# Startup transfers in another order, gate banks copied before a weight cast, and first stores that wait, in an encoder layer on one core

## The chip, the cores and the metric

The kernel runs on one core of one Trainium2 chip. The number is the device time in microseconds of one launch. The kernel before takes 2870.53 us (median of three runs, 2870.37 to 2874.61). Profiles show one execution each, with times counted from the start of its span.

## The reference, cut to what matters

One encoder layer is applied to two sequences of 1024 tokens with 1024 channels, in float32. Stripped to its data flow:

```
h    = rms_norm(x) @ w_in              -> q, k, v, z, xbc, dt
attn = neighbourhood attention, 8 heads of 64, 16 rows x 64 columns of tokens,
       window 8 rows x 16 columns, learned bias rpb per head and offset
ssd  = two scans (forward, backward) over chunks of 128 tokens, 16 heads,
       of silu(conv5(xbc)) with steps softplus(dt); times silu(z); rms_norm
x    = x + rms_norm(concat(rms_norm(attn), ssd) @ w_out)
f    = (gelu(conv3(h2 @ w_gate)) * (h2 @ w_up)) @ w_down,  h2 = rms_norm(x)
y    = x + rms_norm(f)
```

## The kernel before, in words

Each of the five engine programs (SP, PE, ACT, DVE, POOL) is written out by hand in one fixed order; semaphores alone tie them together. The two sequences are done one after the other, s = 0 and s = 1.

**Weights.** A matmul in float32 is made of three in the rounded format: high part times high, high times low, low times high. Weights come in units of 128 x 512. For each unit SP loads 256 KB into one of four slots of `raw` (L589), ACT casts it to `whi` (L1250), DVE takes the difference into `wlo` (L1772) and signals `lo_split`, and PE waits for `lo_split` and then runs the unit's matmuls and signals `weights_used`. `whi` and `wlo` have three slots, so the cast of unit u waits until unit u-3 is used. `split_to(n)` in ACT's and DVE's program does units up to n. The input projection runs through L671 to L673 (12 matmuls of 512 columns per unit and half, 24 where both halves of the tokens are done), the token-major projections of v and z through L701 to L703, the output projection through L1042 to L1044.

**Startup.** SP loads the eight tiles of x and the first weights. PE transposes x (L735) and starts the projection with the units of blocks 0 and 1, first half of the tokens, then second half: these are units 0 to 5. Meanwhile POOL prepares constants in DRAM, in this order. It writes a padded copy of the bias table (L2472, L2475). After two weight units are used it stores zeros into `sums_by_head` (L2479, eight stores) and `less_by_group` (L2481, four stores) and two selector tables into `heads_of_rows` (L2483, L2484). These 14 transfers count up `fixed_saved`; the text calls them the fixed tables. Then come eight transfers from DRAM to DRAM that shift the bias rows (L2486), a wait for them, one load of the result to SBUF (L2489), and 16 masking operations (L2493, L2496), and more stores and loads that build the attention tables. All of POOL's transfers go through one queue, q0. DVE waits for `fixed_saved` to reach 14 transfers right after the splits of units 0 to 5 and before that of unit 6, because the sources of these stores are scratch tiles that are written again:

```
                if s == 0:
                    dve.wait_ge(S["fixed_saved"], 16 * 14)
                split_to(uend(j_in(DT_BLOCK)) + 1)
```

**Attention.** A loop over 64 steps `st` handles one block of queries per step: scores on PE (L818), bias and maximum on DVE (L1987, L1991), exponential on ACT (L1421), scaling on DVE (L2003), transposes and the product with v on PE (L832, L845), copies on ACT (L1429, L1378). Between them PE runs projection units as filler (`with_unit`). From st = 32 the filler is the projection of z in four groups of eight units. At st = 40, 48 and 56 a group is complete and ACT copies its four banks out of G (`copy_z`, two copies L1389, banks 2 and 3 first). The next group's first matmuls (L701) need the first copy. In these steps ACT's program has `split_to` and then `copy_z`. ACT's exponential of the same step comes behind both, and DVE's bias addition comes behind its own `split_to`.

**Output projection and x1.** The last groups of the output projection hold tokens in tiles 4 to 7. Tile i's row of the new x (`x1`) is added by DVE (L2171, signal `x1_ready`), and POOL stores it to `x_by_token` (L2718), tiles 4, 5, 6, 7, 0, 1, 2, 3. POOL waits for the first two stores before it goes on to the third, DVE waits for them later, before it writes over their rows. PE waits for the last two units, 22 and 23 of the last group, together, as both go into the banks of tile 6 and then of tile 7.

Of the kernel before, what the change touches and what calls it, by code (L numbers as in the profile page):

```python
# [13 lines left out]
HEADS, DH = 8, 64  # L14
PAIRS = HEADS // 2
# [55 lines left out]
J_OUT = len(JOBS)  # L71
# [4 lines left out]
J_AHEAD = len(JOBS)  # L76
# [9 lines left out]
def j_in(b):  # L86

    return b + 2 if b < X_BLOCK else J_X + b - X_BLOCK
# [10 lines left out]
UNIT_CHUNKS, UNITS_TO, RAW_OF, RAW_TO, RELEASE = [], [0], [], [0], []  # L99
# [33 lines left out]
def uend(job):  # L133

    return UNITS_TO[job + 1]
# [4 lines left out]
H, H_LO, XBC, Q, K = 0, 8, 16, 28, 32  # L140
# [31 lines left out]
def ahead(st):  # L172

    return UNITS_TO[j_in(X_BLOCK + 4)] + (st // 2 + 2 if st < 32 else st - 16 + (2 if st % 8 == 1 else 3))
# [52 lines left out]
def encoder(nc, x, w_in, w_tok, w_out, w_gu, w_down, params, skip, rpb, gains, y):  # L227
# [3 lines left out]
    with ctx:  # L231
# [3 lines left out]
        def sem(name):  # L235
            return ctx.enter_context(nc.semaphore(name))
# [26 lines left out]
        arena, arena_r = Arena([f for f, _ in regions]), Arena([r for _, r in regions])  # L263
# [38 lines left out]
        def t(i, n=T, o=0):  # L302
            return tmp[:, at(i) + o:at(i) + o + n]
# [234 lines left out]
        pad_dram = nc.dram_tensor("padded_bias", (HEADS * 15, 127), F, kind="Internal").ap()  # L538
        sw_dram = nc.dram_tensor("sums_of_down", (HALF_K, 2, P, D), F, kind="Internal").ap()
        f_dram = nc.dram_tensor("f_by_chunk", (F_KEPT, P, T), F, kind="Internal").ap()  # L540
        bias_dram = nc.dram_tensor("bias_tables", (PAIRS, P, 960), F, kind="Internal").ap()
# [6 lines left out]
        S = {n: sem(n) for n in names.split()}  # L548
# [665 lines left out]
        def _(act):  # L1214
# [17 lines left out]
            for s in range(SEQS):  # L1232
                def nth(name, k):

                    return s * PER[name] + k
# [3 lines left out]
                def split_to(n):  # L1239

                    while units[0] < min(n, UNITS_W):
                        u, r = units[0], RAW_OF[units[0]]
                        if r is not None:
                            act.wait_ge(w_in_sem[r % RAW_SLOTS], (s * LOADS[r % RAW_SLOTS] + r // RAW_SLOTS + 1) * 16)
                        else:
                            p, o = divmod(u - UNITS_TO[J_SEVEN], 7)
                            act.wait_ge(S["s_ready"], nth("s_ready", 4 * p + (0, 2, 1, 3, 0, 0, 4)[o]))
                        act.wait_ge(S["weights_used"], nth("weights_used", max(0, u - SPLIT_SLOTS + 1)))
                        w = slice(0, UNIT_CHUNKS[u] * P)
                        nc.scalar.copy(whi[:, u % SPLIT_SLOTS, w], weights_of(u)).then_inc(S["hi_split"], 1)  # L1250
                        units[0] += 1
# [130 lines left out]
                def copy_z(m, ps=range(2)):  # L1382

                    act.wait_ge(S["weights_used"], nth("weights_used", uend(J_Z + m)))
                    for p in ps:
                        if m == 0:
                            act.wait_ge(S["conv_done"], nth("conv_done", 11 + p))
                        act.wait_ge(S[f"z_saved{p}"], nth(f"z_saved{p}", 16 * m))
                        nc.scalar.mul(t(2 + p, T, 2), spans((p1, p0)[p]), 0.5).then_inc(S["z_copied"], 1)  # L1389
# [22 lines left out]
                m.then_inc(S["coef_exp"], 1)  # L1412

                for st in range(UNITS + 1):
                    split_to(min(ahead(st), UNITS_TO[J_OUT]))
                    if st >= 40 and st % 8 == 0 and st < UNITS:
                        copy_z((st - 40) // 8)
                    if st < UNITS:
                        act.wait_ge(S["s_biased"], nth("s_biased", st + 1))
                        p_ = pbuf[:, st % 2, 0:key_count(st)]  # L1420
                        nc.scalar.activation(p_, p_, ACT.Exp, bias=nmx[:, st % 2:st % 2 + 1],  # L1421
                                             accum_out=rsum[:, st % 2:st % 2 + 1]).then_inc(S["p_exp"], 1)
                    if 1 <= st <= UNITS:
                        u = st - 1
                        act.wait_ge(S["pt_done"], nth("pt_done", u + 1))
                        act.wait_ge(S["o_done"], nth("o_done", max(0, u - 1)))
                        _, cb, rb = unit_of(u)
                        w, n = 4 * KEY_COLS[cb][1], -(-KEY_ROWS[rb][1] // 4) * P
                        nc.scalar.copy(ptbuf[0:w, u % 2, 0:n], A[0:w, 2, 0:n]).then_inc(S["pt_out"], 1)  # L1429
                    if 2 <= st:  # L1430
                        rows_out(st - 2)
                    if st % 4 == 0 and st <= 32:
                        copy_x(3 + st // 4)
                    if st % 4 == 0 and 4 <= st <= 36:
                        tanh_x(st // 4 + 2)
                    if st >= 40 and st % 8 in (1, 3):
                        q = 2 * ((st - 40) // 8) + st % 8 // 2
                        act.wait_ge(S["z_copied"], nth("z_copied", q + 1))
                        tanh_half(12 + q, t(2 + q % 2, T, 2))
# [140 lines left out]
                for v in range(4, UNITS_TO[J_AHEAD] - UNITS_TO[J_OUT]):  # L1580
# [20 lines left out]
                    if v in (51, 52, 54, 55):  # L1601
                        n = 2 * (51, 52, 54, 55).index(v)
# [849 lines left out]
        def _(pool):  # L2452
            n = [0]
# [20 lines left out]
            pool.wait_ge(S["table_read"], 32)  # L2474
            pool.dma_start(pad_dram[:, 48:79], rpb).then_inc(S["table_read"], 16)  # L2475
            pool.wait_ge(S["table_read"], 48)
            pool.wait_ge(S["weights_used"], 2)
            for c in range(TT):
                pool.dma_start(sums_dram[:, c, :, :].rearrange("p h n -> p (h n)"), t(3)[0:64]).then_inc(S["fixed_saved"], 16)  # L2479
            for c in range(0, TT, 2):  # L2480
# [1 line left out]
            pool.wait_ge(S["fixed_made"], 1)  # L2482
            pool.dma_start(fixed_dram[:, 0:T], t(1)[0:64]).then_inc(S["fixed_saved"], 16)  # L2483
            pool.dma_start(fixed_dram[:, T:T + HALF], t(2, HALF)[0:64]).then_inc(S["fixed_saved"], 16)  # L2484
            for h in range(HEADS):
                pool.dma_start(bass.AP(bias_dram.tensor, h * 64 * 960, [[64, 15], [960, 64], [1, 64]]),  # L2486
                               bass.AP(pad_dram.tensor, h * 15 * 127 + 63, [[127, 15], [-1, 64], [1, 64]])).then_inc(S["table_read"], 16)
            pool.wait_ge(S["table_read"], 48 + 16 * HEADS)
            pool.dma_start(arena[:, K:K + PAIRS, 0:960], bias_dram.rearrange("a p n -> p a n")).then_inc(S["table_read"], 16)  # L2489
            pool.wait_ge(S["table_read"], 48 + 16 * HEADS + 16)  # L2490
            for h in range(HEADS):
                v = arena[(h % 2) * 64:(h % 2) * 64 + 64, K + h // 2, 0:960].rearrange("p (a n) -> p a n", a=15)
# [56 lines left out]
            for s in range(SEQS):  # L2549
                def nth(name, k):  # L2550

                    return s * PER[name] + k
# [144 lines left out]
                def load_residual(i):  # L2697

                    pool.dma_start(x1_row(i), x[s, i * P:(i + 1) * P, :]).then_inc(S["x_res3" if i % 4 == 3 else f"x1_in{i % 4}"], 16)
# [12 lines left out]
                settled()  # L2712
                for i in range(4, TT):
                    load_residual(i)
                for n, i in enumerate((4, 5, 6, 7, 0, 1, 2, 3)):
                    pool.wait_ge(S["x1_ready"], nth("x1_ready", i + 1))
                    settled()
                    pool.dma_start(x1_dram[i * P:(i + 1) * P, :], x1_row(i)).then_inc(S["x1_saved"], 16)  # L2718
                    if n == 1:
                        pool.wait_ge(S["x1_saved"], nth("x1_saved", 32))  # L2720
                    if n == 3:
                        pool.wait_ge(S["x1_saved"], nth("x1_saved", 64))
# [131 lines left out]
```

## Time and profile before

| | |
|---|---|
| median of three runs | 2870.53 us |
| the profiled execution | 2868.67 us, span 2867.0 us |
| PE busy | 2781.1 us (97%) |
| DVE, ACT, POOL busy | 2007.4, 1285.8, 595.6 us |
| PE's share of the chain that ended last | 78% |
| TensorE clock granted, mean | 0.994 |

PE is busy nearly all the time, so what counts is where it is not: 86 us in all, of which 15.4 us are the wait for the first x. A stall of PE anywhere moves all that follows, unless something later waits for another engine anyway. The profiled execution is 1.86 us below the median.

### The profile page before, as it was taken

The numbers are of one execution on the slowest core, as the hardware profiler recorded it, in microseconds if no ns is written. First come the engines' busy times: TensorE is split into PE (matmuls) and PEld (weight loads), VectorE is DVE, ScalarE is ACT, GpSimd is POOL, SyncE is SP. The second block draws the span as 40 slices with busy tenths as digits, with TensorE's granted clock in tenths as the row PEclk, the third lists the DMA queues.
The fourth block names the chain that finished last, engine by engine and source line by source line (L and its number), as shares of the span: only waits on it lengthen the run. The fifth ranks groups of instructions, "written<-read, shape, count | busy, mean of one in ns | idle before, by whom it ended". The sixth has DMA issues, their size and how long they took to land.

```text
span 2867.0 us, 36494 instructions
## 1 busy us (share of the span) xinstructions
PE 2781.1 (97%) x12752; PEld 2209.2 (77%) x12752; DVE 2007.4 (70%) x3128; ACT 1285.8 (45%) x2561; POOL 595.6 (21%) x845
## 2 busy tenths in 40 slices
PE   7999999999999999999999999999999999999997
PEld 5778777668787778888878787876677788888886
DVE  3657754884789987775747577458767777778656
ACT  4324555355643323344543255553666433333444
POOL 3723222560014430000100322227400000000001
PEclk9999999999999999999999999999999999999999
DMA  7452232314545541253532412332345222114334
GB/s 226 114 167 65 60 113 85 120 52 160 183 144 181 183 150 55 65 177 118 197 109 70 134 61 68 115 93 95 115 128 191 70 89 81 59 59 151 103 122 143
DMA packets 151253, 334.83 MB, mean 117 GB/s; under 512 B 22353, under 2 KB 25073, under 8 KB 151072
## 3 DMA queue, kind: packets, MB, share of 16 engines
q1 hardware_dynamic: 114864, 206.73, 22.6%
q0 software_dynamic: 36208, 125.77, 13.4%
q8 instruction: 103, 1.69, 0.2%
q14 instruction: 78, 0.64, 0.1%
HBM read 264.51 MB, written 69.90 MB: 117 GB/s over the span
## 4 chain that ended last, share of the span: by engine, by line
PE 78%; DVE 12%; issue 4%; ACT 4%; DMA 1%; POOL 1%; DVEq 0%; SPq 0%; ACTq 0%; POOLq 0%
PE A L1124 4%; PE A L1125 4%; PE A L1126 4%; PE G L1124 4%; PE A L1178 4%; PE A L1176 4%; PE A L1177 4%; PE G L1125 4%; PE G L1126 4%; PE G L671 4%; PE G L672 4%; PE G L673 4%; PE G L701 3%; PE G L702 3%; PE G L703 3%
## 5 line engine op out<-in xcount | busy, mean ns | idle before, releaser
L1772 DVE TENSOR_TENSOR wlo<-raw,whi 128x512 fp32r<-128x512 f32 x626 | 439.5, 708 | 466.6 <-ACT whi L1250 458.0
L1250 ACT CAST whi<-raw 128x512 fp32r<-128x512 f32 x630 | 383.4, 620 | 435.9 <-PE A L1178 151.6
L671 PE MATMUL G<-arena_rounded,whi 128*128 128x512 f32 x768 | 318.9, 415 | 10.8 <-DVE wlo L1772 8.0
L673 PE MATMUL G<-arena_rounded,wlo 128*128 128x512 f32 x768 | 304.3, 396 | 0.0
L672 PE MATMUL G<-arena_rounded,whi 128*128 128x512 f32 x768 | 304.2, 396 | 0.0
L1124 PE MATMUL G<-arena_rounded,whi 128*128 128x512 f32 x560 | 222.0, 396 | 0.6 <-DVE wlo L1772 0.4
L1124 PE MATMUL A<-arena_rounded,whi 128*128 128x512 f32 x560 | 221.8, 396 | 0.5 <-DVE wlo L1772 0.4
L1126 PE MATMUL A<-arena_rounded,wlo 128*128 128x512 f32 x560 | 221.5, 396 | 0.0
L1126 PE MATMUL G<-arena_rounded,wlo 128*128 128x512 f32 x560 | 221.5, 396 | 0.0
L1125 PE MATMUL G<-arena_rounded,whi 128*128 128x512 f32 x560 | 221.5, 395 | 0.0
L1125 PE MATMUL A<-arena_rounded,whi 128*128 128x512 f32 x560 | 221.4, 395 | 0.0
L1176 PE MATMUL A<-whi,arena_rounded 128*128 128x512 f32 x528 | 208.7, 395 | 0.0
L1178 PE MATMUL A<-whi,arena_rounded 128*128 128x512 f32 x528 | 208.6, 395 | 0.0
L1177 PE MATMUL A<-wlo,arena_rounded 128*128 128x512 f32 x528 | 208.6, 395 | 0.0
L1250 ACT CAST whi<-small 128x512 fp32r<-128x512 f32 x160 | 98.3, 621 | 228.8 <-DVE small L2273 118.3
L671 PEld LDWEIGHTS G<-arena_rounded,whi 128*128 128x128 f32 x768 | 144.9, 189 | 49.5 <-DVE wlo L1772 10.1
L673 PEld LDWEIGHTS G<-arena_rounded,wlo 128*128 128x128 f32 x768 | 144.7, 188 | 34.8
L672 PEld LDWEIGHTS G<-arena_rounded,whi 128*128 128x128 f32 x768 | 145.0, 189 | 33.7
L1421 ACT ACTIVATE small<-small,nmx 128x192 f32<-128x192 f32 (+3 forms) x128 | 66.4, 519 | 200.4 <-DVE nmx L1991 200.4
L701 PE MATMUL G<-whi,arena_rounded 128*128 128x512 f32 x320 | 138.2, 432 | 5.5 <-ACT small L1389 4.7
L1772 DVE TENSOR_TENSOR wlo<-small,whi 128x512 fp32r<-128x512 f32 x160 | 116.2, 726 | 21.1 <-ACT whi L1250 17.4
L1124 PEld LDWEIGHTS G<-arena_rounded,whi 128*128 128x128 f32 x560 | 105.2, 188 | 28.4 <-issue 1.4
(361 smaller groups left out, 6161.8 us busy)
## 6 DMA issues: line engine op xcount, KB each, us to landing
raw<-w_gu_tiles SPq DMA_DIRECT2D x184, 256.0 KB, 3.3
raw<-w_out_rows SPq DMA_DIRECT2D x144, 256.0 KB, 2.8
raw<-w_tok_tiles SPq DMA_DIRECT2D x96, 256.0 KB, 2.7
raw<-w_in_tiles SPq DMA_DIRECT2D x92, 256.0 KB, 2.8
raw<-sums_of_down SPq DMA_DIRECT2D x88, 256.0 KB, 2.6
raw<-w_down_rows SPq DMA_DIRECT2D x66, 256.0 KB, 2.8
f_by_chunk<-small POOLq DMA_DIRECT2D x24, 512.0 KB, 4.5
arena<-w_down_rows POOLq DMA_DIRECT2D x22, 512.0 KB, 6.6
```

What stands on the lines that cost most here:

```text
L671: nc.tensor.matmul(out, whi[:, u % SPLIT_SLOTS, w], hi, start=first, stop=False)
L672: nc.tensor.matmul(out, whi[:, u % SPLIT_SLOTS, w], lo, start=False, stop=False)
L673: return nc.tensor.matmul(out, wlo[:, u % SPLIT_SLOTS, w], hi, start=False, stop=last)
L701: nc.tensor.matmul(bank(i), h_hi(k, half)[:, cs], w_hi, start=k == 0, stop=False)
L1124: nc.tensor.matmul(bank, w_hi, hi(kk), start=kk == 0 and not onto, stop=False, skip_group_check=True)
L1125: nc.tensor.matmul(bank, w_hi, lo(kk), start=False, stop=False, skip_group_check=True)
L1126: m = nc.tensor.matmul(bank, w_lo, hi(kk), start=False, stop=kk == UC - 1, skip_group_check=True)
L1176: nc.tensor.matmul(out, ring(n, 0)[:, cs], w_hi, start=i == 0 and not onto, stop=False, skip_group_check=True)
L1177: nc.tensor.matmul(out, ring(n, 0)[:, cs], w_lo, start=False, stop=False, skip_group_check=True)
L1178: return nc.tensor.matmul(out, ring(n, 1)[:, cs], w_hi, start=False, stop=i == HALF_K - 1, skip_group_check=True)
L1250: nc.scalar.copy(whi[:, u % SPLIT_SLOTS, w], weights_of(u)).then_inc(S["hi_split"], 1)
L1772: tt(wlo[:, u % SPLIT_SLOTS, w], weights_of(u), whi[:, u % SPLIT_SLOTS, w].bitcast(F), ALU.subtract).then_inc(S["lo_split"], 1)
```

## The change

There are three edits. POOL's startup now waits for one used weight unit, not for two; it issues the eight bias transfers and their load to SBUF first, and the 14 transfers of the fixed tables behind that load. ACT's steps 40, 48 and 56 have `copy_z` ahead of `split_to`. And POOL's first store of an x1 tile waits in addition until all but the last two units of the output projection are used.

```
-                    split_to(min(ahead(st), UNITS_TO[J_OUT]))
                     if st >= 40 and st % 8 == 0 and st < UNITS:
                         copy_z((st - 40) // 8)
+                    split_to(min(ahead(st), UNITS_TO[J_OUT]))
...
-            pool.wait_ge(S["weights_used"], 2)
+            pool.wait_ge(S["weights_used"], 1)
+            for h in range(HEADS):
+                pool.dma_start(bass.AP(bias_dram.tensor, h * 64 * 960, [[64, 15], [960, 64], [1, 64]]),
+                               bass.AP(pad_dram.tensor, h * 15 * 127 + 63, [[127, 15], [-1, 64], [1, 64]])).then_inc(S["table_read"], 16)
+            pool.wait_ge(S["table_read"], 48 + 16 * HEADS)
+            pool.dma_start(arena[:, K:K + PAIRS, 0:960], bias_dram.rearrange("a p n -> p a n")).then_inc(S["table_read"], 16)
             for c in range(TT):
                 pool.dma_start(sums_dram[:, c, :, :].rearrange("p h n -> p (h n)"), t(3)[0:64]).then_inc(S["fixed_saved"], 16)
...
             pool.dma_start(fixed_dram[:, T:T + HALF], t(2, HALF)[0:64]).then_inc(S["fixed_saved"], 16)
-            for h in range(HEADS):
-                pool.dma_start(bass.AP(bias_dram.tensor, h * 64 * 960, [[64, 15], [960, 64], [1, 64]]),
-                               bass.AP(pad_dram.tensor, h * 15 * 127 + 63, [[127, 15], [-1, 64], [1, 64]])).then_inc(S["table_read"], 16)
-            pool.wait_ge(S["table_read"], 48 + 16 * HEADS)
-            pool.dma_start(arena[:, K:K + PAIRS, 0:960], bias_dram.rearrange("a p n -> p a n")).then_inc(S["table_read"], 16)
...
+                pool.wait_ge(S["weights_used"], nth("weights_used", UNITS_TO[J_AHEAD] - 2))
                 for n, i in enumerate((4, 5, 6, 7, 0, 1, 2, 3)):
                     pool.wait_ge(S["x1_ready"], nth("x1_ready", i + 1))
```

POOL's queue at the startup stood like this before, with the line, the operation and the semaphores it waits for:

```order
L2475 DMA padded_bias<-rpb 120x31 [waits table_read]
L2479 DMA sums_by_head<-small 64x1024 [waits weights_used,table_read]
L2479 DMA sums_by_head<-small 64x1024 x7
L2481 DMA less_by_group<-small 64x1024 x4
L2483 DMA heads_of_rows<-small 64x1024 [waits fixed_made]
L2484 DMA heads_of_rows<-small 64x512
L2486 DMA bias_tables<-padded_bias 15x64x64 x8
L2489 DMA arena<-bias_tables 128x4x960 [waits table_read]
L2493 AFFINE_SELECT arena<-arena 64x15x48 [waits table_read]
```

The same place in the changed kernel:

```order
L2475 DMA padded_bias<-rpb 120x31 [waits table_read]
L2479 DMA bias_tables<-padded_bias 15x64x64 [waits weights_used,table_read]
L2479 DMA bias_tables<-padded_bias 15x64x64 x7
L2482 DMA arena<-bias_tables 128x4x960 [waits table_read]
L2484 DMA sums_by_head<-small 64x1024 x8
L2486 DMA less_by_group<-small 64x1024 x4
L2488 DMA heads_of_rows<-small 64x1024 [waits fixed_made]
L2489 DMA heads_of_rows<-small 64x512
L2493 AFFINE_SELECT arena<-arena 64x15x48 [waits table_read]
```

The fixed tables now stand behind the bias transfers, behind the wait for their landing, and behind the 1920 KB load in the queue. DVE's order and PE's order are the same in both kernels, so DVE's wait for `fixed_saved` stands where it stood.

On ACT the first of the six steps (s = 0, st = 40) moves like this:

```order
 L1378 COPY arena<-A 64x4x16
-L1250 CAST whi<-raw 128x512 [waits weights_used,w_in0]
 L1389 ACTIVATE small<-G 128x1024 [waits z_saved0,conv_done,weights_used]
 L1389 ACTIVATE small<-G 128x1024 [waits z_saved1,conv_done]
+L1250 CAST whi<-raw 128x512 [waits weights_used,w_in0]
 L1421 ACTIVATE small,rsum<-small,nmx 128x256 [waits s_biased]
```

The cast goes behind the two copies and stays ahead of the exponential.

## Rows read from the trace of the kernel before

**Rows 1.** The chain of waits at startup: start us, us, what.

```profile
27.38 4.89 POOL sums_by_head L2479 x8
...
34.92 13.51 DMA heads_of_rows<-small
48.45 0.70 DVE wlo L1772
```

**Rows 2.** PE's timeline, units 0, 1 and 6: start, us, operation, idle before.

```profile
23.63 0.40 PE L673 MATMUL G<-arena_rounded,wlo 128*128 128x512 f32 x1
...
26.43 0.40 PE L673 MATMUL G<-arena_rounded,wlo 128*128 128x512 f32 x1
...
49.20 0.79 PE L671 MATMUL G<-arena_rounded,whi 128*128 128x512 f32 x1 [4.57 <-DVE wlo L1772]
```

**Rows 3.** POOL's timeline, the bias transfers and their load.

```profile
35.47 6.52 POOL L2486 DMA_DIRECT2D bias_tables<-padded_bias  x8
58.30 0.81 POOL L2489 DMA_DIRECT2D arena<-bias_tables  x1 [16.31 <-DMA bias_tables<-padded_bias]
```

**Rows 4.** DMA issues up to 400 us: count, KB each, median us to landing.

```profile
sums_by_head<-small POOLq DMA_DIRECT2D x8, 256.0 KB, 6.0
bias_tables<-padded_bias POOLq DMA_DIRECT2D x8, 240.0 KB, 14.4
arena<-bias_tables POOLq DMA_DIRECT2D x1, 1920.0 KB, 8.6
less_by_group<-small POOLq DMA_DIRECT2D x4, 256.0 KB, 10.7
```

**Rows 5.** The landing times of L2479 alone.

```profile
DMA to landing us min/median/max: 3.1/6.0/8.9
```

**Rows 6.** Windows: us, engines' busy us, PEclk, DMA share, GB/s.

```profile
30.00:44.60 14.60, 13.46 (x68) 10.01 (x68) 7.21 (x12) 6.91 (x12) 11.98 (x19) 1.00 0.96 215
49.20:54.00 4.80, 4.80 (x12) 3.83 (x13) 1.24 (x2) 0.62 (x1) 0.00 (x0) 0.56 1.04 303
62.00:64.00 2.00, 2.00 (x10) 1.63 (x9) 0.66 (x1) 0.62 (x1) 0.00 (x0) 1.00 1.05 438
```

**Rows 7.** Waits of PE in the whole span: total us, times, longest us.

```profile
PE G L701 <- ACT small L1389: 4.7, 6, 0.8
PE A L1042 <- DVE wlo L1772: 3.2, 4, 1.9
```

**Rows 8.** Timeline of all engines around the copy at st = 40.

```profile
391.62 0.62 ACT L1250 CAST whi<-raw 128x512 fp32r<-128x512 f32 x1
391.75 0.91 PE L845 MATMUL A<-small 128*128 128x128 f32 x6
392.27 1.94 ACT L1389 ACTIVATE small<-G 128x1024 f32<-128x1024 f32 x2
393.44 0.47 PE L701 MATMUL G<-whi,arena_rounded 128*128 128x512 f32 x1 [0.79 <-ACT small L1389]
394.93 0.35 DVE L2003 TENSOR_SCALAR small<-small,rinv 128x256 f32<-128x256 f32 x1
399.71 0.38 PE L832 MATMUL A<-ident,small 128*128 128x128 f32 x2
```

**Rows 9.** Timelines of POOL, ACT and PE, end of the output projection, both sequences.

```profile
768.24 0.54 POOL L2718 DMA_DIRECT2D x_by_token<-arena  x1 [5.03 <-DVE arena L2171]
773.84 0.62 ACT L1250 CAST whi<-raw 128x512 fp32r<-128x512 f32 x1 [2.45 <-DMA raw<-w_out_rows]
775.32 0.47 PE L1042 MATMUL A<-whi,arena_rounded 128*128 128x512 f32 x1 [1.85 <-DVE wlo L1772]
783.05 0.53 POOL L2718 DMA_DIRECT2D x_by_token<-small  x1 [14.28 <-DVE small L2171]
...
2189.65 0.47 PE L1042 MATMUL A<-whi,arena_rounded 128*128 128x512 f32 x1 [0.38 <-DVE wlo L1772]
```

**Rows 10.** The landing times of all transfers of `x_by_token`.

```profile
DMA to landing us min/median/max: 2.9/4.6/9.2
```

## The prediction, on record before the changed kernel ran

> **What bounds the kernel now.** I read the page's busy times first: PE is busy 97% of the span, so the change can only act through PE's idle time, its clock, or a new stall. Next I read the chain of waits over the first 100 us [rows 1]. It runs through POOL's issue of the eight zero stores, the landing of `heads_of_rows` at 48.45 us and DVE's split L1772 of unit 6. PE goes on at 49.20, after 4.57 us of idle time [rows 2]. So the end of the fixed tables already lies on the path. Then I read POOL's timeline and the issues there [rows 3, 4], the windows for the load of the DMA engines and the clock [rows 6], and for the other two edits PE's waits in the whole span [rows 7] and the timelines where they fall [rows 8, 9]. The sum is made against the profiled execution, 2868.67 us, and carried to the median, which is 1.86 us above it.
>
> **First edit, startup.** Each step is dated on the old time axis.
>
> 1. Start. POOL began at 27.38 [rows 1], 0.55 after the end of unit 1's last matmul, 26.43 + 0.40 = 26.83 [rows 2]. Unit 0's last matmul ends at 23.63 + 0.40 = 24.03, so POOL now starts at 24.6.
> 2. Bias transfers. Their issue takes 6.52 us [rows 3] and ends at 31.1. Before, they drained in 58.30 - 48.45 = 9.85 us behind a full queue, with weight loads between. Now the DMA engines are free, so the issue paces them. A transfer of like size landed 3.1 us after its issue at best [rows 5]: the last is issued 0.8 before 31.1, so the earliest end is 33.4. At the worst they drain in the old 9.85 us after the start of POOL's queue plus some 2.5 us, 37. I take 33.7, near the fast end, as nothing else is in the queue.
> 3. The load, issued at 34.0, landed in 8.6 us before [rows 4]. Its queue time is not shown. Its 1920 KB (1.97 MB) would take 9.1 us at the 215 GB/s of one window and 4.5 at the 438 of another, in which it was itself in flight [rows 6]. I take 5.7, nearer its own window. If it overlapped the stores completely, it would cost only its issue, 0.81 [rows 3].
> 4. Fixed tables. From first issue to release of DVE they took 48.45 - 27.38 = 21.1 us for 8 x 256 + 4 x 256 + 384 = 3456 KB [rows 1, 4]. Issuing took about 8 us, so it is the DMA engines that set this: they were 96% busy from 30.0 to 44.6 and moved 215 GB/s [rows 6]. The same bytes from the same tiles will take the same time. The end is 34.0 + 5.7 + 21.1 = 60.8, and I take 60.5, as the queue no longer starts empty. The bounds are 34.0 + 0.8 + 20.6 = 55.4 with full overlap, and 37 + 8.6 + 21.1 = 66.7 with nothing overlapped.
>
> DVE cannot do the split of unit 6 before that. Behind this wait stand all of DVE's later splits, PE waits for them, and SP's weight loads wait for DVE's `lo_split`. PE's stall grows by 60.5 - 48.4 = 12.1 us (bounds 7.0 and 18.3). Nothing hides it: PE ran out of split units at 44.6 before and will do so again.
>
> 5. Clock. After the old stall PE ran from 49.20 to 54.00 at a granted 0.56 [rows 6], partly at the lower level, which cost 4.8 x 0.44 = 2.1 us. The new idle time is some 16.7 us, so this comes back at least as much. I add 1.0, between nothing and a second 2.1.
>
> What the early bias work can give: POOL's masking starts at about 43.5, when all 14 stores are issued and the load is home, where it was 58.30 + 8.6 = 66.9 [rows 3, 4]. What keeps PE waiting in this stretch is the fixed tables alone [rows 1, 2], so the early tables are worth nothing.
>
> **Second edit, z banks.** PE waits for the first of the two copies six times, 4.7 us in all [rows 7]. At st = 40 [rows 8], PE's last attention matmuls end at 392.65, the cast stands at 391.62, and the copies follow at 392.27. With the copies first, the first one runs from 391.62 to 392.64 and PE goes on 0.15 later at 392.79, not at 393.44. That is 0.65 us six times, 3.9 us. The cost is that the cast, DVE's split of that unit, and with it the bias addition and the exponential of the step come 1.94 us later. The scaled row came at 394.93 + 0.35 = 395.28 and moves to 397.2. PE asks for it at 399.71, or 399.06 once it is earlier: 1.8 us are left, as PE has 12 filler matmuls in between. The unit of the late cast is two steps away. So the whole 3.9 stays. Bounds: a gain of 4.7, if the wait goes altogether, and a loss of 1, if the chain of a step uses up its slack and more.
>
> **Third edit, stores.** Just before the last two output units, PE waits 1.85 us in the first sequence and 0.38 in the second [rows 9]. The releaser is DVE's split, behind a cast that itself waited 2.45 us for its weight load. Stores of 512 KB were in the DMA engines, the second issued at 768.24 [rows 9]. Without them the cast is ready as soon as a `whi` slot is free, about 772.2 against 773.84, and 0.15 us remain of PE's wait. I count 1.7 + 0.3 = 2.0 us. The delayed stores are issued when PE reaches the last two units, 773.5 and 774.1. POOL waits for both before the third store, which came at 783.05 and will come at about 781.3. With the median landing of 4.6 us they are home at 778.7, and with the largest, 9.2, at 783.3 [rows 10]. DVE's wait for them comes later still. The weight loads of the next units compete with them, but ACT is then busy with statistics, with some 2 us to spare. Bounds 2.2 and -1.
>
> **The sum.** 12.1 + 1.0 - 3.9 - 2.0 = +7.2 us. From 2868.67 that is 2875.9, and on the scale of the medians 2870.53 + 7.2 = 2877.7.
>
> **The rivals.**
>
> *Load and stores overlap, and little more.* Then the fixed tables are home at 55.4, the stall grows by 7.0, the clock costs as before, and the sum is 7.0 - 5.9 = +1.1: 2871.6. For it speaks that the load reads DRAM and the stores write it. Against it: before, with only stores in the queue, the engines were 96% busy, and a second direction found no room.
>
> *The fixed tables drain fast.* A window exists in which the same engines moved 438 GB/s [rows 6], while that load and weights were in flight. If the stores went at that rate, load and tables (5376 KB, 5.5 MB) would take 12.6 us from 35.3, and with 2 us to land (a single 256 KB took 3.1 at best [rows 5]) DVE would be free at 49.9. The stall grows by 1.5, and the sum is 1.5 - 5.9 = -4.4: 2866.1, not slower. The mechanism decides once the stores exceed about 350 GB/s. Against it: at 215 GB/s the engines were full, so each transfer was slow, and there was no room for a faster queue. The Trainium skill (DMA: Bandwidth & Descriptors, Anatomy of one DMA, SWDGE path) gives a transfer 2.0 us plus its bytes at 436 GB/s; by that rule the stores are out in about 10 us, an estimate from the page, and the first edit costs next to nothing. The trace disagrees: 3456 KB took 21.1 us [rows 1].
>
> *The bias transfers stay slow.* They move short rows, and took 9.85 us in the old trace for fewer bytes than the load. If they end at 37 and the rest is not overlapped, the fixed tables are home near 66, the stall grows by 17.5, and the sum is 17.5 + 2 - 5.9 = +13.6: 2884.1.
>
> *An edit does not do what it says.* If the last casts wait for their loads for another reason than the stores, the third edit gives 0 to 0.5, and if the second only moves PE's wait into the next step, it gives 0. Each alone moves the sum to +9 or +11: 2879.2 or 2881.6. For the third, the loads follow each other every 1.4 us in any case; against both, the rows name the releaser.
>
> **Chances.** Within 0.2% is within 5.7 us of 2870.53, about what a measurement of this kernel can tell from no change. Forecast, 2875 to 2881: 0.52, of which a quarter lies within 0.2%. Overlap, 2871.6: 0.20. Slow bias transfers, 2884: 0.10. An edit without effect, 2879 to 2882: 0.10. Fast drain, 2866: 0.08, half of it low enough to be faster by over 0.2%. Summed, with the overlap case and a quarter of the forecast as the same: slower 0.58, same 0.37, faster 0.05. The range is 2869 to 2884.5: it leaves out the fast drain and the worst of the slow transfers.
>
> **What would show it.** Right: the chain of waits at startup goes through L2482 and the new L2484 to L2489; DVE's first L1772 behind its wait stands near 60.5, PE's first L671 behind its long gap near 61.3 with some 16.7 us of idle, and the clock is low around it; PE's wait for L1389 is under 1 us over six times; its wait at L1042 before the last output units is under 0.3; the third store of x1 still follows its own row. Wrong: `heads_of_rows` landing before 55 breaks step 4, the load issued after 36 breaks step 2, and a wait of PE at L832 in steps 41, 49 or 57 breaks the second edit.

## The result, and the profile after

The changed kernel takes 2877.66 us (median of 14 runs, 2875.71 to 2883.0). The kernel before, run beside it, takes 2873.56 (14 runs, 2869.07 to 2874.74). The ratio is 1.0019, with a 95% interval from 1.0011 to 1.0026. So it is slower by 0.19%, measurably so, though by less than 0.2%. The forecast was 2877.7 us. Its profiled execution took 2876.23 us with a span of 2874.5, which is 7.5 us over the span before.

The page of the changed kernel shows first that nothing changed in PE's work: 2781.8 us busy against 2781.1. What is new is a stall of PE, with a low clock behind it, in the first slices.

```profile
PE 2781.8 (97%) x12752; PEld 2210.3 (77%) x12752; DVE 2006.9 (70%) x3128; ACT 1284.6 (45%) x2561; POOL 600.8 (21%) x845
PE   5999999899999999999999999999999999999997
PEclk8999999999999999999999999999999999999999
```

The chain of waits at startup, the answer to [rows 1] (start us, us, what):

```profile
24.37 5.93 POOL bias_tables L2479 x7
30.29 5.71 DMA bias_tables<-padded_bias
36.28 0.80 POOL arena L2482
37.08 4.27 POOL sums_by_head L2484 x8
41.35 2.10 POOL less_by_group L2486 x4
43.45 0.51 POOL heads_of_rows L2488
43.96 16.95 DMA heads_of_rows<-small
60.93 1.03 DVE wlo L1772
62.00 0.79 PE G L671
```

All of POOL's startup now lies on the path, in the order in which it is written. The bias transfers and the wait for them take 24.37 to 36.28. The load is issued, and the 14 fixed tables stand behind it. They are home at 60.93, where it was 48.45. PE's timeline (start, us, operation, idle before) shows the stall against [rows 2]. The first row is of the kernel before and opens unit 3, the second opens unit 3 and the third unit 6 in the changed kernel:

```profile
30.70 0.50 PE L671 MATMUL G<-arena_rounded,whi 128*128 128x512 f32 x1 [1.07 <-DVE wlo L1772]
31.44 0.50 PE L671 MATMUL G<-arena_rounded,whi 128*128 128x512 f32 x1 [2.07 <-DVE wlo L1772]
62.00 0.79 PE L671 MATMUL G<-arena_rounded,whi 128*128 128x512 f32 x1 [16.62 <-DVE wlo L1772]
```

The gap before unit 6 has 16.62 us of idle time, not 4.57. The one before unit 3 was 1.07 us and is 2.07 now. POOL's timeline, to be set against [rows 3]:

```profile
24.37 6.81 POOL L2479 DMA_DIRECT2D bias_tables<-padded_bias  x8 [10.43 <-PE G L673]
36.28 0.80 POOL L2482 DMA_DIRECT2D arena<-bias_tables  x1 [5.10 <-DMA bias_tables<-padded_bias]
61.70 13.48 POOL L2502 DMA_DIRECT2D bias_by_block<-arena  x24 [0.29 <-POOL arena L2496]
173.68 0.61 POOL L2582 DMA_DIRECT2D sums_by_head<-small_rounded  x1 [35.73 <-DVE small_rounded L1919]
```

The last row says what the early bias tables are worth: POOL then waits 35.73 us for DVE at L2582, where it waited 8.67 in the trace before. Nearly all of the time it has gained is spent waiting.

DMA landings, first of the bias transfers, then of the last fixed table (against [rows 5] and [rows 1]):

```profile
DMA to landing us min/median/max: 3.3/4.0/5.7
DMA to landing us min/median/max: 16.9/16.9/16.9
```

The windows (us, engines' busy us, PEclk, DMA share, GB/s) over the bias transfers, the fixed tables and the time after the stall, for [rows 6]:

```profile
24.00:34.00 10.00, 7.93 (x35) 6.08 (x34) 4.33 (x6) 3.41 (x8) 6.81 (x8) 1.00 0.79 195
37.00:60.00 23.00, 8.20 (x38) 5.61 (x36) 5.27 (x9) 6.42 (x11) 20.32 (x30) 0.79 0.94 263
64.00:66.00 2.00, 2.00 (x6) 1.52 (x5) 0.00 (x0) 0.00 (x0) 2.00 (x5) 0.50 0.97 286
```

The DMA engines are 94% busy from 37 to 60, so the tables again wait for the engines and not for POOL. After the stall the clock stands at its lower level of 1.2 GHz (0.50).

PE's waits in the whole span (total us, times, longest), for [rows 7]. L1389 is no longer among those listed:

```profile
PE G L671 <- DVE wlo L1772: 21.0, 8, 16.6
PE A L1042 <- DVE wlo L1772: 2.0, 4, 0.8
```

The step st = 40, for [rows 8], now with the copies ahead of the cast:

```profile
404.27 1.94 ACT L1389 ACTIVATE small<-G 128x1024 f32<-128x1024 f32 x2
404.39 0.91 PE L845 MATMUL A<-small 128*128 128x128 f32 x6
405.44 0.47 PE L701 MATMUL G<-whi,arena_rounded 128*128 128x512 f32 x1
406.10 0.62 ACT L1250 CAST whi<-raw 128x512 fp32r<-128x512 f32 x1
408.84 0.35 DVE L2003 TENSOR_SCALAR small<-small,rinv 128x256 f32<-128x256 f32 x1
411.70 0.38 PE L832 MATMUL A<-ident,small 128*128 128x128 f32 x2
```

PE's L701 follows its last attention matmul without a wait. The scaled row is ready at 409.19 and PE asks for it at 411.70, so 2.5 us of slack are left.

The end of the output projection, for [rows 9], first sequence, then PE's row and the third store of the second:

```profile
783.50 0.62 ACT L1250 CAST whi<-raw 128x512 fp32r<-128x512 f32 x1 [1.40 <-DMA raw<-w_out_rows]
784.81 1.55 POOL L2719 DMA_DIRECT2D x_by_token<-arena  x2 [118.23 <-PE A L1044]
784.99 0.47 PE L1042 MATMUL A<-whi,arena_rounded 128*128 128x512 f32 x1 [0.81 <-DVE wlo L1772]
792.72 0.53 POOL L2719 DMA_DIRECT2D x_by_token<-small  x1 [6.36 <-DVE small L2171]
2197.20 0.47 PE L1042 MATMUL A<-whi,arena_rounded 128*128 128x512 f32 x1 [0.19 <-DVE wlo L1772]
2205.76 0.53 POOL L2719 DMA_DIRECT2D x_by_token<-small  x1 [7.05 <-DMA x_by_token<-arena]
```

The cast still waits 1.40 us for its weight load with no store in the engines. In the second sequence POOL's third store waits for the landing of the first two and not for DVE, which costs PE nothing.

PE runs the same 12752 matmuls in the same order in both kernels, so their starts can be subtracted one by one. Between the two profiled executions PE's first matmul is 0.3 us earlier. From there the difference changes in steps: +1.0 at unit 3; +12.1 at unit 6, whose first matmul is therefore 12.8 us later (62.00 against 49.20); +0.5 by the clock behind the stall; -0.64 near 143 us; -0.65 at each of the six copies; -1.05 and -0.20 at the output projections. Those are all the steps that last, and the last matmul is 7.57 us later.

### The profile page after: what moved, and what is told of

Its sections match the earlier page's. It is cut to its first block, busy times and chain, and to the rows that moved or that the text cites. A ratio compares the mean times of both kernels' runs of the same rounds, so it can differ in the third digit from the quotient of the medians.

```text
span 2874.5 us, 36494 instructions
## 1 busy us (share of the span) xinstructions
PE 2781.8 (97%) x12752; PEld 2210.3 (77%) x12752; DVE 2006.9 (70%) x3128; ACT 1284.6 (45%) x2561; POOL 600.8 (21%) x845
## 4 chain that ended last, share of the span: by engine, by line
PE 78%; DVE 12%; issue 4%; ACT 3%; DMA 2%; POOL 1%; DVEq 0%; SPq 0%; ACTq 0%; POOLq 0%
PE A L1124 4%; PE A L1125 4%; PE A L1126 4%; PE G L1124 4%; PE A L1176 4%; PE A L1178 4%; PE A L1177 4%; PE G L1126 4%; PE G L1125 4%; PE G L671 4%; PE G L673 4%; PE G L672 4%; PE G L701 3%; PE G L702 3%; PE G L703 3%
## 5 line engine op out<-in xcount | busy, mean ns | idle before, releaser
L701 PE MATMUL G<-whi,arena_rounded 128*128 128x512 f32 x320 | 138.2, 432 | 1.6 <-ACT small L1362 0.7
L1772 DVE TENSOR_TENSOR wlo<-small,whi 128x512 fp32r<-128x512 f32 x160 | 116.2, 726 | 20.8 <-ACT whi L1250 17.1
```

What stands on the lines that cost most here:

```text
L701: nc.tensor.matmul(bank(i), h_hi(k, half)[:, cs], w_hi, start=k == 0, stop=False)
L1772: tt(wlo[:, u % SPLIT_SLOTS, w], weights_of(u), whi[:, u % SPLIT_SLOTS, w].bitcast(F), ALU.subtract).then_inc(S["lo_split"], 1)
```

## The experiments

Each median is compared with that of the kernel before on the same chip: 2869.79 us (2868.04 to 2874.85, 15 runs) for the first four, 2873.21 (2867.71 to 2876.37, 15 runs) for the next four and 2871.72 (2869.56 to 2878.29, 21 runs) for the last three. Some kernels ran once, and what is read of them is their profile. Steps are differences of PE's starts from the profiled execution before, counted from PE's first matmul. Starts of low clock are on each execution's own time axis.

### The startup edit alone, and the other two without it

`e1_startup_only` is the kernel before with the first edit, all of the POOL part of the diff. `e2_z_and_stores` has the two others.

> The kernel before with the startup edit alone (bias transfers and load first, from one used weight unit on). Theory A, that the whole loss is DVE's wait for the fixed tables: PE's first matmul of unit 6 stands near 62.0 us with 16.6 us of idle ahead, and from there to the end all is as before but later: +13 us against before, 2882 to 2884 where before is 2870. The six waits for L1389 are back with 4.7 us. Rival B, that part of the 12.8 us is given back later in the run because something else catches up: +9 or less.

Measured: 2885.99 us (2882.29 to 2889.5, 5 runs), ratio 1.0054 (1.0041 to 1.0067). The bias transfers took 7.45 us to land here, the load was issued at 38.61, and PE's unit 6 began at

```profile
63.59 0.80 PE L671 MATMUL G<-arena_rounded,whi 128*128 128x512 f32 x1 [18.51 <-DVE wlo L1772]
```

That is 14.5 us later than before, and 17.4 at the end. In between, 3.3 us came with a stretch of low clock that starts at 1944 us, and 1.7 with longer waits near 2000 and 2207 us, and 2.1 were given back elsewhere. So all 13 us that theory A expected are there, and 4 more, and rival B falls. That everything behind the stall is as before, as theory A had it, isn't so.

> The changed kernel with the old startup. Theory A: the z edit gives 0.65 us at each of six places and the stores' wait 1.1 in the first sequence and 0.2 in the second, sum -5.2 against before; PE's gap before unit 6 is the old 4.57. If the 1.07 us of the stores' edit was cut short by chance (a weight load that took 4.5 us), the first sequence gives 1.7 here and the sum is -5.8. Rival B, that the two edits gained only because the startup had moved everything: less than 2 us.

Measured: 2868.78 us (2864.52 to 2873.32, 11 runs), ratio 0.9994 (0.9985 to 1.0003). PE's starts show the whole gain, six steps of -0.65, and -1.10 and -0.20 for the stores, and yet the last matmul is only 0.2 us earlier. The rest was given back where neither edit works, in and right behind the scans. Windows of the kernel before and of this one, 600 to 700 us:

```profile
600.00:700.00 100.00, 96.39 (x479) 75.77 (x478) 63.64 (x117) 58.46 (x139) 27.43 (x24) 1.00 0.33 114
```

```profile
600.00:700.00 100.00, 98.16 (x474) 77.78 (x473) 63.54 (x117) 58.41 (x139) 28.02 (x24) 0.97 0.33 112
```

PE is busier for fewer matmuls, at a granted clock of 0.97 in place of 1.00. The stretch of low clock at 538 us of the kernel before is missing, and three others have come. Across the one from 513 us PE falls back by 3.3 us, across the one from 626 by 1.0 and across the one from 1445 by 1.4.

So the signs on PE's own starts are as forecast: the first edit loses and the other two gain. The totals don't add up, however. The first edit alone ends 17.4 us later and the other two alone 0.2 us earlier, and all three together 7.8 us later. What differs is the clock in the scans and some waits, and by its own median `e2_z_and_stores` isn't told from the kernel before.

### The wait moved to where it is needed

DVE's wait for the fixed tables stands ahead of the splits of unit 6, which do not touch the tables' sources. The first thing that writes there in program order is a copy on ACT. `e3_wait_moved` is the changed kernel with that wait moved, and `e5_old_order_wait_moved` the same with POOL's old order:

```
@@ ACT, block DT_BLOCK
+                        act.wait_ge(S["fixed_saved"], 16 * 14)
                         nc.scalar.copy(u_, psum(b)[DT_ROWS:2 * DT_ROWS])
@@ DVE
-                if s == 0:
-                    dve.wait_ge(S["fixed_saved"], 16 * 14)
                 split_to(uend(j_in(DT_BLOCK)) + 1)
```

> The changed kernel, but the wait for the fixed tables leaves DVE's program (ahead of unit 6) and stands in ACT's, ahead of the first write over their sources, the copy at the dt block (near 91 us before). Theory A, the transfers are harmless and only the place of the wait costs: no PE gap at unit 6, no low clock there, so 16.6 and 2.6 us go, and the time is 2877.7 - 19 = 2858 to 2860, faster than before by 0.4%. Rival B, the transfers themselves starve the weight loads in 42 to 60 us: PE then waits for L1772 behind late casts by 4 to 10 us, and the time is 2862 to 2870.

Measured: 2857.93 us (2856.66 to 2861.16, 5 runs), ratio 0.9958 (0.9945 to 0.997). The gap at unit 6 is gone; the gap before unit 3 stays at 2.08.

> The kernel with the z and stores edits, the old startup order, and the wait for the fixed tables moved to ACT's copy at the dt block. Against e3 it differs in the order of the startup transfers alone. Theory A, the order itself is worth nothing once no one waits for it: PE's idle at unit 6 is gone, the four DVE operations L1808 take 2.74 us and not 3.6, PE is 1.0 us earlier than in e3 from unit 3 on, 2855 to 2859, within 0.1% of e3. Rival B, the earlier tables of e3 helped something later: this kernel is slower than e3 by 2 us or more.

Measured: 2859.91 us (2857.93 to 2864.75, 5 runs), ratio 0.9961 (0.9948 to 0.9973). Its gap before unit 3 is small again, 1.19 us, and at unit 6 a short wait remains, behind a weight load that took 11.09 us to land:

```profile
30.62 0.50 PE L671 MATMUL G<-arena_rounded,whi 128*128 128x512 f32 x1 [1.19 <-DVE wlo L1773]
50.84 0.47 PE L671 MATMUL G<-arena_rounded,whi 128*128 128x512 f32 x1 [0.67 <-DVE wlo L1773]
```

At unit 6 PE is 1.1 us ahead of `e3_wait_moved`, as theory A had it, and at the end 0.3 behind. So the whole loss of the first edit hung on DVE's wait. Without it the two orders cannot be told apart, and both kernels are faster than before and after. What the moved wait gives by itself is read against the same kernel with the wait in its old place: 2859.91 us against the 2868.4 of `e8_z_and_stores_again` below, on one chip. Of these 8.5 us, PE's starts show 4.3 by 120 us. The rest is in the scans and behind them, where the stretches of low clock fall elsewhere.

### What the stall is made of

`e4_load_last` is the changed kernel with the wait for the bias transfers and the load put behind the fixed tables; the eight bias transfers stay first:

```
-            pool.wait_ge(S["table_read"], 48 + 16 * HEADS)
-            pool.dma_start(arena[:, K:K + PAIRS, 0:960], ...)
             for c in range(TT):
             ... (the 14 fixed tables)
+            pool.wait_ge(S["table_read"], 48 + 16 * HEADS)
+            pool.dma_start(arena[:, K:K + PAIRS, 0:960], ...)
```

> The changed kernel with the wait for the bias transfers and their load to SBUF put behind the 14 fixed transfers; the bias transfers stay first. Theory A, the queue q0 is first in, first out and full: the fixed tables begin when the bias transfers have drained (about 33) and take their 18 to 19 us, DVE is freed at 51 to 53, so the load and the wait ahead of it cost 8 to 10 of the 12.8 us and the bias transfers 3 to 4. Rival B, the bias transfers as such are what makes the stores slow: DVE is freed at 57 or later.

Measured (one run, 2872.23 us, span 2870.5): PE's unit 6 starts at

```profile
53.18 0.79 PE L671 MATMUL G<-arena_rounded,whi 128*128 128x512 f32 x1 [8.16 <-DVE wlo L1772]
```

That is 8.8 us earlier than in the changed kernel and 4.0 later than before. So about 9 of the 12.8 us come from the wait and the load, and 4 from eight more transfers in front. The changed kernel's own trace splits the 9: POOL waits 5.10 us for the bias transfers, and from the first store to DVE's release it takes 23.9 us with the load in front, where it took 21.1 before and 20.8 here.

`e6_both_halves` asks what sets the rate of the fixed tables. Every zero store read partitions 0 to 63 of one tile; here every second one reads 64 to 127:

```
-                pool.dma_start(sums_dram..., t(3)[0:64])...
+                pool.dma_start(sums_dram..., t(3)[64 * (c % 2):64 * (c % 2) + 64])...
-                pool.dma_start(less_dram..., t(3)[0:64])...
+                pool.dma_start(less_dram..., t(3)[64 * (c // 2 % 2):64 * (c // 2 % 2) + 64])...
```

> The changed kernel, but every second zero store takes its zeros from partitions 64 to 127 and not from 0 to 63. Theory A, the rate of the stores (196 to 215 GB/s) is set on the side of the 64 partitions they read: with both halves in use the fixed tables are home 5 to 8 us earlier, PE resumes near 55. Rival B, it is set by the engines or by DRAM: no change, 61 to 63.

Measured (one run, 2873.41 us, span 2871.7). PE's unit 6, and two windows behind the landing of the load, with the tables still in flight, first of the changed kernel and then of this one:

```profile
57.42 0.80 PE L671 MATMUL G<-arena_rounded,whi 128*128 128x512 f32 x1 [9.65 <-DVE wlo L1772]
```

```profile
45.00:60.00 15.00, 0.38 (x2) 0.00 (x0) 0.00 (x0) 1.53 (x2) 12.81 (x15) 0.68 0.96 241
46.00:56.00 10.00, 1.77 (x8) 1.10 (x6) 0.00 (x0) 1.53 (x2) 8.57 (x11) 0.74 0.91 354
```

The last fixed table landed 10.96 us after its issue, at 45.02, and not 16.95 after it. The same bytes in the same queue are home 5 us earlier, at 354 GB/s where it was 241, with the DMA engines over 90% busy and weight loads among the transfers in both. So where the zero stores read sets their rate. That it is the number of partitions, and not that all twelve read the very same rows, is the likely reading, but this run changes both.

`e7_bias_later` lets POOL start two units later, `weights_used` 3 in place of 1. It asks whether the slower DVE, and with it the gap before unit 3, comes from POOL's issues:

> The changed kernel with the bias transfers held until three weight units are used, not one. POOL then issues them from about 34.5 us, past DVE's four operations L1808 at 27 to 31. Theory A, issuing the eight bias transfers is what slows these (3.56 us where before has 2.74) and costs PE 1.0 us at unit 3: they take 2.74 again and PE's wait there is 1.07, not 2.07, while the stall at unit 6 ends 10 us later, near 72. Rival B, the slowdown is chance or comes from weight loads: 3.4 us or more stay.

Measured (one run, 2885.14 us, span 2883.4). DVE's four operations at L1808 near 28 us, in the kernel before, in the changed kernel and in this one (start, us for all four):

```profile
27.30 2.74 DVE L1808 TENSOR_SCALAR arena<-arena,stat 128x1024 f32<-128x1024 f32 x4
```

```profile
27.24 3.56 DVE L1808 TENSOR_SCALAR arena<-arena,stat 128x1024 f32<-128x1024 f32 x4
```

```profile
28.39 2.74 DVE L1808 TENSOR_SCALAR arena<-arena,stat 128x1024 f32<-128x1024 f32 x4
71.02 0.79 PE L671 MATMUL G<-arena_rounded,whi 128*128 128x512 f32 x1 [25.28 <-DVE wlo L1772]
```

With the issues out of the way each takes 0.685 us again and not 0.89, and the gap before unit 3 is 1.04. The price is at unit 6, which starts 9 us later than in the changed kernel: POOL's chain begins 7 us later, at 31.35, and it waits 8.10 us for its bias transfers rather than 5.10. It isn't any issue of POOL that slows DVE: in the kernel before, the zero stores were issued from 27.38 on, beside the same four operations, and these took 0.685 us each.

### Whether the loss in the scans is chance

`e8_z_and_stores_again` is `e2_z_and_stores` unchanged, timed and profiled a second time, and `e11_before_repeated` the kernel before.

> The same kernel as e2 once more. Its profile had PE's gains of 5.2 us at the seven places, but a low granted clock near 513 and 626 us, where before's profile has none, and its median was only 1.0 under before. Theory A, where the low stretches fall differs from one execution to the next of the same kernel: this profile has them elsewhere, and the time spreads over 2865 to 2873 again. Rival B, they belong to this kernel's timing: the same stretches at the same places, and the median is again within 2 us of before.

Measured: 2868.4 us (2866.71 to 2869.34, 11 runs), ratio 0.9985 (0.9976 to 0.9994). The stretches of low clock start at 49.6, 513.8, 626.4, 1445.6 and 1954.2 us, all within 0.5 us of where they were in the first profile. So theory A fell for this kernel. The rival's second part missed: the median is 4.8 us below the kernel before, and not within 2. This kernel took the same on both chips (2868.78 and 2868.4), and the kernel before did not (2869.79 and 2873.21), so its gain of 0.06% or 0.15% hangs on what it is compared with.

> The kernel before, unchanged, profiled once more. Theory A (the stretches of low clock belong to a kernel's timing): they start within 1 us of 46.7, 538.2 and 1954.7 us again, and the starts of PE's matmuls agree within 0.5 us all along. Theory B (they differ from one execution to the next): at least one stands elsewhere, by 10 us or more, and the difference between two profiled executions is then uncertain by some 2 us for each.

Measured (one run, 2871.66 us, span 2870.0): they start at 48.6, 540.1 and 1960.1 us. PE began 0.8 us later here. With that taken off, the first two stand 1.1 to 1.2 us later than in the first profile and the third 4.6, and the third is half as long. Neither theory holds as it was put: the first asked for 1 us, the second for 10. In this execution PE also waited 2.26 us at the last output units, where it had been 1.85, and 1.1 us more near 1990 us, and its last matmul is 3.0 us later. Even so, there are three stretches near the same places, and none of the additional ones of `e2_z_and_stores`.

### The two small edits apart

> Before with the second edit alone. Theory A (each edit's own effect is what the traces of both edits showed, and the rest is clock): the six waits of PE for the copies go, 0.65 us each, so the starts of PE's matmuls lie 3.9 us earlier after the sixth, and 0.65 us more may go near 143 us if that belongs to this edit. PE waits at L1042 as before, 3.2 us over four times. The median is 3 to 4.5 us under before (ratio 0.9984 to 0.999) if the stretches of low clock stay at the starts 46.7, 538.2 and 1954.7 us, and 0 to 2 us under before if a further stretch appears in the scans, as it did with both edits. Theory B (the two edits only work together, since the casts they move are in the same queue): the ladder shows steps of another size.

`e9_z_alone`, copies ahead of the cast and nothing else: 2869.01 us (2867.47 to 2875.24, 11 runs), ratio 0.9992 (0.9983 to 1.0001). The six steps of -0.65 are all there, and PE's waits for L1389 are gone. The last matmul is 0.9 us earlier and not 3.9. Low clock stands at 512.9, 543.6 and 625.5 us, and across these PE falls back by 4.1 us. Its windows:

```profile
500.00:600.00 100.00, 92.12 (x448) 61.98 (x447) 83.96 (x80) 38.91 (x67) 65.75 (x44) 0.95 0.32 100
600.00:700.00 100.00, 98.18 (x474) 77.92 (x473) 63.32 (x117) 58.31 (x139) 27.74 (x24) 0.97 0.33 112
```

So the stretches near 513 and 626 us come with this edit. The size of the shift alone doesn't decide it: at 620 us PE's matmuls stand 0.4 us later here than before, in the next run 0.3 us later, and there no stretch follows.

> Before with the third edit alone. Theory A: PE's wait at L1042 before the first output unit of the first sequence falls from 1.85 to about 0.8 us, the second from 0.38 to 0.2, a gain of 1.1 to 1.3 us, below what the medians can tell (ratio 0.9990 to 1.0003). Theory B (the stores also slow the loads of the units before): 2 us or more. PE's waits for L1389 stay at 4.7 us over six times.

`e10_stores_alone`, the one `wait_ge` for POOL: 2871.32 us (2868.66 to 2873.98, 11 runs), ratio 0.9996 (0.9987 to 1.0005). PE's waits at L1042 sum to 1.8 us. Those of `e9_z_alone`, which lacks this edit, sum to 2.6:

```profile
PE A L1042 <- DVE wlo L1772: 1.8, 4, 0.7
```

```profile
PE A L1042 <- DVE wlo L1772: 2.6, 4, 1.2
```

PE's wait before the last output units of the first sequence varies from execution to execution without the edit: 1.85, 1.20, 2.26 and, in `e1_startup_only`, 0.93 us. In the nine profiles with it, it is 0.65 to 0.96. So the edit is worth between nothing and 1.6 us there, some 0.8 on average. Further on, additional low clock (0.95 from 1900 to 2000 us, 0.94 from 2000 to 2060) costs 4.3, and the last matmul is 3.3 us later. The median does not tell this kernel from the one before.

## Why the prediction was right

The forecast of 2877.7 us and its mechanism, a longer stall at unit 6 against two small gains, held. Point by point:

- **What bounds.** PE is busy 97% before and after, and the end of the fixed tables was on the path and remained there. `e3_wait_moved` and `e5_old_order_wait_moved` show it: without DVE's wait the order of the transfers changes the time by nothing that can be measured.
- **Step 1, start.** POOL began at 24.37, forecast 24.6.
- **Step 2, bias transfers.** This term of the stall was 2.3 us too small: 36.0 and not 33.7. The last was issued near 30.3 and took 5.71 us, where the best landing of a zero store, 3.1 us, was taken. The worst bound, 37, was nearer, and in `e1_startup_only` it was passed. The prediction's own sign against this step came up: the load was issued after 36, at 36.28. The step that fails is that the issue paces them because nothing else is in flight. Nothing else was: the weight loads before had landed at 21.5 us, and the next was issued at 31.42. The eight transfers by themselves kept the engines 79% busy from 24 to 34 us, at 195 GB/s, and landed later and later behind their issue, from 3.3 us for the first to 5.7 for the last.
- **Steps 3 and 4, load and tables.** From the issue of the load to DVE's release it took 60.93 - 36.28 = 24.7 us, where 26.5 was counted. With 21.1 for the tables, 3.6 are left for the load, and 5.7 was taken: it overlapped the stores in part, more than assumed and less than in the overlap rival, which had 0.8. This error and that of step 2 cancelled, and the end at 60.93 is 0.4 us from 60.5. That was luck. `e6_both_halves` shows why the stores were slow at 215 GB/s though a window with 438 exists: they all read the same 64 partitions. The rival in which they drain fast fails on this. The Trainium skill (DMA: Bandwidth & Descriptors, Anatomy of one DMA, SWDGE path) gives 2.0 us plus bytes at 436 GB/s, by which the 3456 KB are out in about 10 us, an estimate from the page. The trace disagrees: they took from 37.08 to 60.93, with the load in flight until 45.
- **The stall.** 12.80 us on PE's own time, forecast 12.1. The prediction did not price the microsecond lost before unit 3, where DVE's L1808 ran slower beside POOL's issues. As PE runs dry before unit 6 in any case, that loss comes out of the idle time that follows, and adds nothing to the 12.80.
- **Step 5, clock.** 0.53 us were added behind the stall, forecast 1.0. The stretch of low clock is longer, but PE stands still in most of it.
- **Copies.** 6 x 0.65 = 3.9 forecast, 6 x 0.65 measured, also alone. No wait at L832 took its place.
- **Stores.** 2.0 forecast, 1.25 measured. Two of the signs named for it failed: PE's wait in the first sequence is 0.81 us and not under 0.3, and in the second sequence the third store waits for the first two. The step that fails is that the cast would be ready as soon as a slot was free: it still waited 1.40 us for its weight load, which took 4.5 us to land with no store in the engines. The stores were part of the cause only, and as the wait was 1.85 us in one profile before and 2.26 in the other, the gain holds for the pair of executions compared.
- **Not priced.** -0.64 us near 143 us. It comes with the first edit: six profiles with the new order have it (-0.62 to -0.64), and six further ones with the old order have -0.27 to +0.14. So the early bias tables were worth some 0.5 us, where the prediction had them at nothing. In the kernel before POOL is still at its masking (L2532, L2534) until 143 us. In the changed kernel that ends at 129, and PE's short wait is gone. The rows below are PE and DVE before, then DVE in the changed kernel. That POOL's masking is what slows DVE is read from them and was not tested, and it isn't the whole: in `e10_stores_alone` the same operation takes 0.74 us and PE still waits 0.46:

```profile
143.12 0.50 PE L701 MATMUL A<-whi,arena_rounded 128*128 128x512 f32 x1 [0.27 <-DVE wlo L1772]
140.63 0.84 DVE L1894 TENSOR_SCALAR small<-rows,halves 32x1024 f32<-32x1024 f32 x1
153.57 0.74 DVE L1894 TENSOR_SCALAR small<-rows,halves 32x1024 f32<-32x1024 f32 x1
```

12.8 + 0.5 - 3.9 - 1.25 - 0.64 is 7.5 us, the difference of the two spans. That it agrees with the forecast of 7.2 so closely is in part luck: the stall was 0.7 us longer and the stores gave 0.75 less than forecast, the clock cost 0.5 less and 0.6 came from a term that was not priced. Over all runs side by side the loss is 0.19%, some 5.4 us, and 4.1 from one median to the other. The profiled execution before lies 4.9 us below the median beside it (2868.67 against 2873.56), and the repeated profile has a span of 2870.0, so a part of the 7.5 may belong to that one execution and not to the change.

## What to carry to other kernels

When a wait ties the fast engine to a group of transfers, ask first whether the wait stands at the first thing that needs it. Moving one wait to the instruction that overwrites the sources took 8.5 us off, 0.3%, and left nothing to gain from the order of the transfers. And a saving of half a microsecond is to be read on the matmuls' own starts right behind it, since the clock somewhere else can hide it in the total or add to it.

## What the runs showed of the hardware

- **POOL's issues of DRAM-to-DRAM transfers slow DVE.** Eight of them beside four operations of 128x1024 on DVE made each take 0.89 us, not 0.685. Issued 7 us later, they left it at 0.685, and so did POOL's issues of stores from SBUF in the kernel before.
- **Stores that read the same 64 partitions are slow.** With every second zero store on the other half, the same 3456 KB ended 5 us sooner, at 354 GB/s and not 241; the last landed in 10.96 us, not 16.95. Whether the number of partitions or the repeated rows matter was not told apart.
- **Stretches of low clock fall elsewhere after small edits.** In the scans of the kernel before the granted clock falls to 0.5 in two places (538 and 1955 us). With PE's work shifted by 1 to 4 us they stood elsewhere, or others came (513 and 626 us; 1931 and 2043 us), across which PE fell back by 1.0 to 3.3 us. Repeated profiles of one kernel show them at the same places within 0.5 us in one pair, and within 5.5 us in the other. The size of the shift alone doesn't decide between the places, and what does is open.
